# A two-layer hybrid block: lower weight parts on VectorE, the convolution's first tap on ScalarE, the third projection in another bank

### Which function is being tuned?

```python
def causal_dwconv(x, w, b):
    K, C = w.shape
    y = lax.conv_general_dilated(x, w[:, None, :], window_strides=(1,), padding=((K - 1, 0),),
                                 dimension_numbers=('NWC', 'WIO', 'NWC'), feature_group_count=C)
    return y + b
...
def hybrid_mixer(h, layer_idx, w_in, w_out, ...):
    proj = h @ w_in
    split_idx = np.cumsum(IN_SPLIT_SIZES)[:-1].tolist()
    mq, mk, mv, mo, mi, mf, z, xbc, dt_raw, dq, dk, dv = jnp.split(proj, split_idx, axis=-1)
...
    xbc = jax.nn.silu(causal_dwconv(xbc, conv_w, conv_b))
    xs, Bm, Cm = jnp.split(xbc, [SSM_WIDTH, SSM_WIDTH + SSM_GROUPS * SSM_STATE], axis=-1)
...
    for l in range(DEPTH):
        x = x + 0.5 * swiglu_ffn(rms_norm(x, ffn1_norm_w[l]), ffn1_w_gate[l], ffn1_w_up[l], ffn1_w_down[l])
        x = x + hybrid_mixer(rms_norm(x, mix_norm_w[l]), l, w_in[l], w_out[l], ...)
        x = x + 0.5 * swiglu_ffn(rms_norm(x, ffn2_norm_w[l]), ffn2_w_gate[l], ffn2_w_up[l], ffn2_w_down[l])
```

### Which lines change?

In both mixers, GpSimd no longer makes the lower parts of items 4 to 11; VectorE does, in the same places of the step list. The first tap of the convolution with its bias becomes an activation with a per-channel scale and bias (`tap_act`) on ScalarE; taps two to four stay on VectorE. The convolution's temporary becomes one of four buffers of its own instead of one of two shared ones. The sum of item 2 goes to bank 0 instead of bank 4, and TensorE's wait for the reading of item 0 ahead of item 2 is gone.

```diff
--- before.py
+++ after.py
@@ -1577,7 +1577,8 @@
         self.E, self.dg = [cut(8736, 512), cut(9248, 512)], [cut(9760, 128), cut(9888, 128)]
         self.Lg = [[cut(12064 + 1024 * i, 512), cut(12576 + 1024 * i, 512)] for i in range(3)]
         self.dvt, self.mo, self.Yd = v3(cut(6176, 1024), 4), v3(cut(7456, 1024), 4), v3(cut(8736, 1024), 4)
-        self.cvt, self.dg2, self.small_to = k.two, k.two, cut(12064, 512)
+        self.cvt, self.dg2 = [cut(10016 + 512 * i, 512) for i in range(4)], k.two
+        self.small_to = cut(12064, 512)
         self.units()
         self.hp = k.parts(k.hTf, k.low)
         places = [cut(at + 512 * i, 512) for at, n in ((4224, 11), (12576, 5)) for i in range(n)]
@@ -1651,7 +1652,7 @@
 
     def lower(self, i):
 
-        return self.V if i < 4 else self.G
+        return self.V if i < 12 else self.G
 
     def there(self, i):
 
@@ -1798,7 +1799,7 @@
 
         if i >= self.np:
             return 4 + (i - self.np) % 4
-        return 4 + self.nth(i) % 2
+        return 4 + self.nth(i) % 2 if i != 2 else 0
 
     def nth(self, i):
         return sum(it.kind == "fm" for it in self.items[:i])
@@ -1832,7 +1833,6 @@
                 self.norm_spread(e, B[7], 512)
                 self.raw_pe(e, 1, range(2, 8))
             elif name == "sum" and i == 2:
-                e.wait_ge(self.there(0))
                 self.raw_pe(e, 2, range(8))
             elif name in ("sum", "suma") and i < self.np:
                 it = self.items[i]
@@ -2076,6 +2076,8 @@
                 self.norm_act(e, B[7], 512)
             elif name == "scale":
                 self.nhi_act(e, 512, self.hp)
+                for n in range(3):
+                    self.tap_act(e, n, n)
             elif name == "sum" and i < 3:
                 pass
             elif name == "sum" and i < self.np:
@@ -2089,6 +2091,7 @@
                     e.h.copy(self.put(i), B[self.bank(i)][:, :]).then_inc(*S.tick(("put", i, 0)))
                     n = 2 * it.tag[1] + it.half
                     if it.tag[0] == "xbc":
+                        self.tap_act(e, i, n)
                         for c in {3: (0, 1), 4: (2, 3)}.get(n, (n - 1,)):
                             self.silu_act(e, c)
                     elif it.tag[0] == "dqk":
@@ -2203,9 +2206,19 @@
                 e.h.copy(self.op(i)[0], B[self.turn_bank(i)][:, :]).then_inc(*S.tick(("yhi", i)))
             yield
 
+    def tap_act(self, e, i, n):
+
+        k = self.k
+        w = k.coff[f"cw_{self.l}"][0] + 4 * n
+        e.wait_ge(self.there(i))
+        if n >= 4:
+            e.wait_ge(self.V.at(("xbc", n - 4)))
+        act(e, self.cvt[n % 4], self.xbc[:, n, 0:512], ACT.Identity, k.col(f"cb_{self.l}", n), k.cols[:, w:w + 1]).then_inc(
+            *self.S.tick(("tap", n)))
+
     def silu_act(self, e, n):
         e.wait_ge(self.V.at(("conv", n, 3)))
-        act(e, self.xbc[:, n, 3:515], self.cvt[n % 2], ACT.Tanh).then_inc(*self.S.tick(("ctanh", n)))
+        act(e, self.xbc[:, n, 3:515], self.cvt[n % 4], ACT.Tanh).then_inc(*self.S.tick(("ctanh", n)))
 
     def bi(self, s, t):
         return self.bia[:, (s * 4 + t) * 8:(s * 4 + t) * 8 + 8]
@@ -2410,13 +2423,10 @@
 
     def conv_dve(self, e, i, n):
         k, S, V = self.k, self.S, self.V
-        o, a = self.xbc[:, n, :], self.cvt[n % 2]
+        o, a = self.xbc[:, n, :], self.cvt[n % 4]
         w = k.coff[f"cw_{self.l}"][0] + 4 * n
-        e.wait_ge(self.there(i), V.at(("xbc", n - 2) if n >= 2 else ("h", 6 + n)))
-        ts(e, a, o[:, 0:512], k.cols[:, w:w + 1], ALU.mult, k.col(f"cb_{self.l}", n), ALU.add).then_inc(
-            *V.tick(("conv", n, 0)))
         for j in range(1, 4):
-            e.wait_ge(V.at(("conv", n, j - 1)))
+            e.wait_ge(V.at(("conv", n, j - 1)) if j > 1 else S.at(("tap", n)))
             stt(e, a, o[:, j:j + 512], k.cols[:, w + j:w + j + 1], a, ALU.mult, ALU.add).then_inc(*V.tick(("conv", n, j)))
         if n:
             self.silu_dve(e, n - 1)
@@ -2426,7 +2436,7 @@
         S, V = self.S, self.V
         x = self.xbc[:, n, 3:515]
         e.wait_ge(S.at(("ctanh", n)))
-        stt(e, x, x, 1.0, self.cvt[n % 2], ALU.add, ALU.mult).then_inc(*V.tick(("xbc", n)))
+        stt(e, x, x, 1.0, self.cvt[n % 4], ALU.add, ALU.mult).then_inc(*V.tick(("xbc", n)))
 
     def gate_dve(self, e, name):
         k, P, S, V, B = self.k, self.P, self.S, self.V, self.k.bank
```

### What does the profiler show before the change?

One profiled execution on the slowest core, in us unless ns is written; L12 is line 12 of the kernel. 1 busy time (PEld: TensorE's weight loads), 2 busy tenths in 40 slices (PEclk: granted clock), 3 DMA queues, 4 the chain that ended last, 5 costly groups with the idle time before them and its releaser, 6 DMA issues.

```text
span 3240.4 us, 41691 instructions
## 1 busy us (share of the span) xinstructions
PE 3040.0 (94%) x17048; PEld 2334.6 (72%) x17048; DVE 1719.7 (53%) x3256; ACT 1047.9 (32%) x2136; POOL 217.1 (7%) x165
## 2 busy tenths in 40 slices
PE   8999999889999999999999889999899998898887
PEld 6888778768888878888778778888687987333333
DVE  5876684575555555555673565444655665222112
ACT  4222344353332242333444342222343453000002
POOL 0000022230000000000022220000001010000000
PEclk9999999899999999999999899999899889899999
DMA  5544411112222222212211112222212005999997
GB/s 197 194 184 177 156 65 40 40 53 99 94 108 91 91 91 79 79 69 76 91 65 40 40 52 91 91 98 85 91 58 78 2 2 222 377 422 423 422 423 330
DMA packets 66311, 444.41 MB, mean 137 GB/s; under 512 B 7492, under 2 KB 7748, under 8 KB 19656
## 3 DMA queue, kind: packets, MB, share of 16 engines
q1 hardware_dynamic: 61632, 425.75, 34.2%
q10 hardware_dynamic: 2792, 9.43, 0.8%
q0 software_dynamic: 1696, 6.55, 0.5%
HBM read 436.20 MB, written 5.51 MB: 136 GB/s over the span
## 4 chain that ended last, share of the span: by engine, by line
PE 72%; DVE 12%; DMA 6%; ACT 5%; SPq 3%; issue 1%; POOL 0%; ACTq 0%; DVEq 0%
PE ps L180 71%; DVE b L200 6%; DMA b<-in_eg 5%; DVE b L190 4%; SPq L154 3%; ACT b L206 2%; DVE b L195 1%; ACT b L205 1%; ACT b L411 1%; PE ps L309 1%; DVE b L2063 1%; DVE b L196 1%; DMA h_scratch<-b 0%; POOL b L190 0%; DMA b<-in_xt 0%
## 5 line engine op out<-in xcount | busy, mean ns | idle before, releaser
L180 PE MATMUL ps<-b,b 128*128 128x512 f32 (+10 forms) x13750 | 2752.2, 389 | 138.9 <-DVE b L190 54.0
L180 PEld LDWEIGHTS ps<-b,b 128*128 128x128 f32 (+5 forms) x13750 | 2076.9, 184 | 779.2 <-issue 296.8
L190 DVE TENSOR_TENSOR b<-b,b 128x512 f32<-128x512 f32 (+10 forms) x742 | 612.0, 829 | 285.7 <-ACT b L411 168.2
L411 ACT CAST b<-b 128x1024 fp32r<-128x1024 f32 (+2 forms) x408 | 391.2, 961 | 414.2 <-PE ps L180 326.8
L190 DVE TENSOR_TENSOR b<-ps,b 128x64 f32<-128x64 f32 (+5 forms) x613 | 211.3, 361 | 266.8 <-PE ps L180 214.2
L180 PE MATMUL ps<-b 64*64 64x64 f32 (+10 forms) x2848 | 248.1, 276 | 30.1 <-ACT b L2029 16.4
L190 POOL TENSOR_TENSOR b<-b,b 128x1024 fp32r<-128x1024 f32 (+3 forms) x112 | 183.2, 1653 | 1329.7 <-ACT b L411 901.7
L180 PEld LDWEIGHTS ps<-b 64*64 64x64 f32 (+3 forms) x2848 | 211.2, 159 | 62.6 <-issue 21.0
L200 DVE SCALAR_TENSOR_TENSOR b<-ps,b 128x512 f32<-128x512 f32 (+3 forms) x272 | 142.4, 546 | 165.7 <-PE ps L180 140.2
L206 ACT ACTIVATE b<-b 128x512 f32<-128x512 f32 (+7 forms) x287 | 152.9, 539 | 219.8 <-DVE b L200 172.7
L190 DVE TENSOR_TENSOR b<-b,ps 128x512 f32<-128x512 f32 (+1 forms) x114 | 77.1, 678 | 254.6 <-PE ps L180 251.7
(11 more groups left out here) (106 smaller groups left out, 568.5 us busy)
## 6 DMA issues: line engine op xcount, KB each, us to landing
b<-in_eg SPq DMA_DIRECT2D x64, 1024.0 KB, 26.2
b<-in_eu SPq DMA_DIRECT2D x64, 1024.0 KB, 26.9
b<-in_ed SPq DMA_DIRECT2D x64, 1024.0 KB, 26.8
b<-in_wg SPq DMA_DIRECT2D x44, 1024.0 KB, 4.8
b<-in_wu SPq DMA_DIRECT2D x44, 1024.0 KB, 4.8
b<-in_win SPq DMA_DIRECT2D x40, 1024.0 KB, 4.8
b<-in_wd SPq DMA_DIRECT2D x48, 768.0 KB, 4.3
b<-in_wmod SPq DMA_DIRECT2D x24, 1024.0 KB, 6.0
```

The costliest lines, as they stand in the source:

```text
L180: return e.h.matmul(out, l, r, start=start, stop=stop)
L190: return e.h.tensor_tensor(out, a, b, op)
L411: e.h.copy(hi, src).then_inc(*self.S.tick(("hi", i)))
```

### How long did it take before?

| what | before |
|---|---|
| time, median of 3 | 3242.6 us (3240.42 to 3243.59) |
| time of the profiled execution, and its span | 3242.19 us, 3240.4 us |
| TensorE busy | 3040.0 us (94%) |
| VectorE busy | 1719.7 us (53%) |
| ScalarE busy | 1047.9 us (32%) |
| GpSimd busy | 217.1 us (7%) |
| chain that ended last | TensorE 72%, VectorE 12%, DMA 6%, ScalarE 5% |

### What was expected?

VectorE was taken to bound about 406 to 471 us of each mixer: 5.5 plus 4.4 made 9.9 us, taken as 9, 18 in all, less new waits 17 us, so 3225.5 us (3218 to 3234 us).

### Faster or slower?

Change in run time: -0.13%.

| what | before | changed |
|---|---|---|
| time, median (20 runs each) | 3243.39 us (3238.38 to 3248.44) | 3238.38 us (3235.54 to 3244.67) |
| ratio, 95% interval | | 0.9987 (0.9981 to 0.9993) |
| profiled execution, span | 3242.19 us, 3240.4 us | 3236.72 us, 3234.8 us |
| TensorE, VectorE busy | 3040.0, 1719.7 us | 3035.9, 1699.2 us |
| ScalarE, GpSimd busy | 1047.9, 217.1 us | 1059.4, 177.4 us |

The ratio makes 4.2 us (1 - 0.9987, times 3243) and the medians lie 5.0 us apart, where 17 us were forecast. A gain of over 0.2% had been given a chance of 0.91; the ratio makes it 0.13%.

A forecast was written before the change was run, and what follows sets the result against it.

The forecast's parts named there:

- VectorE sets the pace there.: From about 406 to 471 us in the first mixer, alike in the second, VectorE is nearly always busy and TensorE waits.
- What it gains up to there carries to the end.: Behind 471 us TensorE sets the pace, so what VectorE gains before then stays gained to the end.
- 5.5 us for the lower parts plus 4.4 us for the taps make 9.9 us.: VectorE's path per mixer: seven moved lower parts net 5.5 us, eight first taps leaving 4.4 us, together 9.9 us.
- TensorE can follow, that allows 10 to 11 us; I take 9 us a mixer.: TensorE's shorter waits, tighter work from 440.19 to 470.87 us and returning clock allow 10 to 11 us; 9 us taken.
- New waits on ScalarE's taps and its ordered queue: Waits newly arising on ScalarE's taps and ordered queue take a little off 18 us for both mixers, leaving 17 us.
- A tap ready before VectorE needs it: ScalarE has room for the eight first taps of each mixer and finishes each before VectorE needs it.
- The clock did not simply come back.: Judges the claim that TensorE's granted clock of 0.66, from 440.19 to 470.87 us, may return once the waits go.
- The bank.: Item 2's new bank removes TensorE's 2.76 us wait; the next item waits for item 1's reading, keeping about 0.7 us.
- The rival of the prediction,: Denser stretch halves TensorE's clock for 30.7 us, costing 13 to 15 us more per mixer, about 3253 us; slower 0.03.

### Why was the prediction wrong in size and right in direction?

The main cause: in the stretch that the change acts on, about 400 to 471 us in the first mixer and 1599 to 1670 us in the second, TensorE's own work lies close beneath the time that VectorE had set. The stretch took 70.65 us. TensorE's matmuls alone, at full clock and without a wait, come to about 60 us of it (59.7 to 60.5 us in sixteen stretches of eight profiles); the rest was 7.1 us of waits and 3.4 us lost to 6.8 us at half clock. As soon as VectorE has a few microseconds less to do, the chain that ends last goes over to TensorE: in the kernel before it ran over VectorE up to 470.87 us, in the changed kernel over TensorE from 427.85 us on. The change took 2.5 us of the waits and 1.7 us of the clock loss in the first mixer, and brought the stretches down by 4.0 and 3.2 us. It was forecast at 9 us each.

(An item is half a weight tile of a projection, whose sum lies in a bank until it is read; its lower part is the remainder of the weights after rounding; a tap is one of the four steps of the convolution.)

- **"VectorE sets the pace there."** This was right for the kernel before: between 406 and 471 us VectorE was busy for 60.9 of 65 us, and the chain ran over it.

- **"What it gains up to there carries to the end."** This step failed, together with the allowance for TensorE below. It holds for about the first 4 to 6 us of VectorE's gain, as much as either part of the change brought alone. Beyond it VectorE's work runs beside TensorE's: with taps two and three of the convolution left out of the changed kernel, 12 us less for VectorE in each mixer, TensorE's waits stayed at 3.9 us and the time at 0.9982 of the kernel before (0.9973 to 0.9991).

- **"5.5 us for the lower parts plus 4.4 us for the taps make 9.9 us."** The prices of VectorE's operations were right. VectorE makes a lower part in 1.2 us, and with the taps and the bank changed but the lower parts left to GpSimd, six taps took 8.73 us beside two of GpSimd's operations, against 4.56 us without them: 2.1 us for each. This agrees with the Trainium skill, SBUF — State Buffer, § Who interferes with whom, by which a VectorE instruction with two inputs in SBUF contends with a GpSimd instruction that reads SBUF. Each part alone also brought about its price (in single profiles, the clock included): the lower parts alone shortened the stretches by 4.6 and 6.0 us, the taps with the new bank alone by 5.0 and 3.6 us. The sum was wrong. Both together brought 4.0 and 3.2 us, and 4.7 and 3.2 us in a second profile, as the second part finds TensorE in the way. The times are 0.9974, 0.9980 and 0.9983 to 0.9987 of the kernel before, with intervals that overlap.

- **"TensorE can follow, that allows 10 to 11 us; I take 9 us a mixer."** The room was put too large and taken nearly whole. By the prediction's own terms it was 8.6 us in the first mixer: 0.8 us from the new bank, the wait of 2.5 us for a small projection's copy, 1.8 us of short waits and 3.4 us of clock loss. The work from 440.19 to 470.87 us had been put at 22 to 24 us and is 25.4 us (30.7 us less 1.8 us of waits and 3.4 us for the clock). Of the 8.6 us, a new wait kept 2.4 us, a last short wait 0.4 us and the clock 1.7 us, which leaves 4.1 us; 4.0 us were won.

- **The new wait was missed.** "New waits on ScalarE's taps and its ordered queue" were given 1 us in all. In the old kernel GpSimd made the lower part of item 4 beside VectorE; in the new one it stands on VectorE behind the first silu, which waits 1.57 us for a tanh, which stands on ScalarE behind a copy, a tap of 0.82 us and a table load of 1.28 us. TensorE waited 1.6 to 2.4 us for it. With that lower part moved ahead of the second block's convolution the wait was gone and TensorE's waits fell from 3.9 to 2.3 us in each mixer (time 0.9963 of the kernel before, 0.9951 to 0.9975, of six runs). "A tap ready before VectorE needs it" did not hold throughout either: VectorE waited 1.95 us for the one at 457.44 us, but no wait of TensorE followed from that.

- **The clock did not simply come back.** The 6.8 us at half clock of the first stretch became 3.4 us. But between 538 and 550 us, in the same mixer's later part, it was the other way round, 6.8 us instead of 3.4 us, and with a new wait of 0.47 us that took 2.1 us of the gain away. Read microsecond by microsecond, the granted clock there is 0.50 or 1.00, with other values only where it changes. By the Trainium skill, TensorE: Matmul & The Clock Gate, § Part 1: The HAM clock gate, the rate has two states, half and full, set by how busy the array has been; the rows show these two levels. Runs differ by this: in the first mixer, the kernel with item 2 back in bank 4 had 10.2 us at half clock and 4.9 us of waits, and in the second 3.4 us with the same waits. What sets off each fall is not settled; one at 451 us, in the kernel with item 4's lower part moved, had no wait of TensorE ahead of it.

- **The bank.** By the prediction only about 0.7 us of the 2.76 us wait would be won, because the next item then waits for the reading of item 1. That was right for the wait (1.92 us in its place, 0.8 us won), and with item 2 back in bank 4 the waits were 0.95 us longer and the time was no different (0.9982 against 0.9983). In the changed kernel even this was lost again at once: TensorE started on item 4 at 427.85 us, where the kernel before started on it at about 426.5 us, by an estimate from 411.51 us and the 15.05 us that the same 64 matmuls took at full clock with item 2 back in bank 4.

- **The rival of the prediction,** half clock through the whole denser part and 3253 us, did not come: no stretch had over 10.2 us at half clock.

### What carries over to other kernels?

Where two engines work side by side in a stretch, find out which one the chain runs over, and then add up the other's own work: for TensorE, stretch minus its waits minus half of its time at half clock. That remainder is the floor, and several savings on the engine that sets the pace share the one gap above it; they add only until the gap is used up. And when work moves from an idle engine to a busy one, look at what stands in front of it in the new queue: a lower part of 1.2 us cost TensorE 1.6 to 2.4 us, because it came behind a wait for a third engine.

### What did the runs show of the hardware beyond what was expected?

An activation with a scale and a bias column took 0.82 us for 512 elements, against 0.63 us for the plain tanh. The Trainium skill, ScalarE: Activation LUTs, § What ACT_TABLE_LOAD costs, puts an activation with immediate scale and bias at 186 ns plus 0.833 ns for each element and adds about 93 ns for each column operand; 186 + 427 + 2 x 93 ns makes an estimate of 0.80 us, and the trace agrees.

TensorE's time at half clock in this stretch ran from none (lower parts alone, second mixer) to 10.2 us (the kernel before in the second mixer, and item 2 back in bank 4 in the first), 5.1 us of loss. That is more than the whole gain of 4.0 us there, so two single profiles of such a stretch can only be compared with this part taken off.
